# Splitting 28 slabs of the first expert table during the input projection instead of 36 during the merge products

## The edit

The 36 early splits beside the merge and query maps are taken out; 28 are done beside the input map, one with each slab from the 9th to the 36th. The parked slabs are now all four of seven quads, the first 28 slabs of the tiles (the first tile and eight slabs of the second); every later slab is split in place. The raw and split buffers of the early splits lie in `act_buf` during the input map, so that stage's small temporaries move to other homes, and its column of ones is written later. Semaphores are merged (also four pairs in the group norm, left out here), and in the last stage `g2row` shares a freed buffer.

```diff
--- before.py
+++ after.py
@@ -101,7 +101,6 @@
     scores_d = nc.dram_tensor("scores_scratch", (NT, P, 16 * NK), F32, kind="Internal").ap()
     x2_d = nc.dram_tensor("x2_scratch", (NT, P, D), F32, kind="Internal").ap()
     act_d = nc.dram_tensor("act_scratch", (NK, P, NLAT), F32, kind="Internal").ap()
-    pre_d = nc.dram_tensor("split_scratch", (4 * KC + 4, 2, P, D), F16, kind="Internal").ap()
     wgt_d = nc.dram_tensor("wgt_scratch", (P, NLAT // WB, NK * WB), F32, kind="Internal").ap()
 
     with ExitStack() as top:
@@ -126,9 +125,10 @@
         Q_UP, Q_U = M_END // 4, M_END // 4 + KC
         PLAIN, LEAD = 4, 32
         QA = Q_U + LEAD // 4
-        PRE_AT = (6, 22)
-        NPRE = sum(4 * KC - n for n in PRE_AT)
-        QE = QA + NPRE // 2
+        PRE_IN, PRE_AT = 8, (4 * KC, 4 * KC)
+        NPRE = M_END - PRE_IN + sum(4 * KC - n for n in PRE_AT)
+        QE = QA + NPRE // 4
+        pre_d = nc.dram_tensor("split_scratch", (NPRE, 2, P, D), F16, kind="Internal").ap()
 
         def two_power(link, total, tmp, inv, scale):
 
@@ -171,12 +171,12 @@
             @staticmethod
             def pre(q, b):
 
-                return b >= 2 and isinstance(q, int) and QA <= q < QE
+                return isinstance(q, int) and QA <= q < QE
 
             @staticmethod
             def turn(q, b):
 
-                if b < 2 or not isinstance(q, int) or q <= QA:
+                if not isinstance(q, int) or q <= QA:
                     return q
                 return QA if q < QE else q - (QE - QA)
 
@@ -193,8 +193,10 @@
             @staticmethod
             def pairs(q, g):
 
-                sl = 4 * (q - Q_UP) + 2 * g if isinstance(q, int) and q < Q_U else -1
-                return [sl + 2 - n if sl >= n else 0 for n in PRE_AT]
+                if not isinstance(q, int) or q >= Q_U:
+                    return {}
+                sl, first = (4 * q + 2 * g, {2: PRE_IN}) if q < Q_UP else (4 * (q - Q_UP) + 2 * g, {0: PRE_AT[0], 1: PRE_AT[1]})
+                return {k: sl + 2 - n for k, n in first.items() if sl >= n}
 
             @staticmethod
             def scales(q):
@@ -214,7 +216,7 @@
             def load_pre(self, sp, q, b):
                 sp.wait_ge(self.sem("product", b), q)
                 for n, half in enumerate((self.hi[b], self.lo[b])):
-                    sp.dma_start(half[:, :, :].rearrange("p k m -> p (k m)"), pre_d[2 * (q - QA) + b - 2, n]
+                    sp.dma_start(half[:, :, :].rearrange("p k m -> p (k m)"), pre_d[4 * (q - QA) + b, n]
                                  ).then_inc(s(f"pre_ld{b}"), 16)
 
             def square(self, act, q, b):
@@ -222,37 +224,30 @@
                 n = self.turn(q, b)
                 act.wait_ge(self.sem("loaded", b), 16 * n + 16)
                 act.wait_ge(self.sem("total", b // 2), n)
-                act.wait_ge(self.sem("square", (b + 3) % 4), n + 1 if b else self.turn(q, 3))
-                if b == 0 and self.pre(q - 1 if isinstance(q, int) else q, 3):
-                    act.wait_ge(self.sem("square", 1), q)
-                if b == 2:
-                    act.wait_ge(self.sem("square", 1), q + 1)
+                act.wait_ge(self.sem("square", (b + 3) % 4), n + 1 if b else n)
                 nc.scalar.activation(self.junk[:], self.raw[b][:], ACT.Square, accum_out=self.ssq[:, self.col(b)]
                                      ).then_inc(self.sem("square", b), 1)
 
             def total(self, pe, q, g):
                 n, early = self.turn(q, 2 * g), self.pairs(q, g)
-                w = 2 + 2 * sum(e > 0 for e in early)
+                w = 2 + 2 * len(early)
                 pe.wait_ge(self.sem("square", 2 * g), n + 1)
                 pe.wait_ge(self.sem("square", 2 * g + 1), n + 1)
-                pe.wait_ge(self.sem("scaled", 1 - g), q + 1 if g else self.turn(q, 2))
-                if g == 0 and isinstance(q, int) and self.pre(q - 1, 2):
-                    pe.wait_ge(self.sem("scaled", 0), q)
-                for k, e in enumerate(early):
-                    if e:
-                        pe.wait_ge(s(f"pre_sq{k}"), e)
+                pe.wait_ge(self.sem("scaled", 1 - g), n + 1 if g else n)
+                for k, e in early.items():
+                    pe.wait_ge(s(f"pre_sq{k}"), e)
                 nc.tensor.matmul(self.total_ps[g][:, 0:w], ones[:], self.ssq[:, 6 * g:6 * g + w],
                                  start=True, stop=True).then_inc(self.sem("total", g), 1)
 
             def scale(self, dve, q, g):
                 n, early = self.turn(q, 2 * g), self.pairs(q, g)
-                w = 2 + 2 * sum(e > 0 for e in early)
+                w = 2 + 2 * len(early)
                 c = slice(6 * g, 6 * g + w)
                 dve.wait_ge(self.sem("total", g), n + 1)
                 for b in (2 * g, 2 * g + 1):
                     dve.wait_ge(self.sem("split", b), n)
                     dve.wait_ge(self.sem("inverse", b), self.inverses(n))
-                for k, e in enumerate(early):
+                for k, e in early.items():
                     if e > 4:
                         dve.wait_ge(s(f"pre_kept{k}"), e - 4)
                         dve.wait_ge(s(f"pre_split{k}"), e - 4)
@@ -621,17 +616,21 @@
                     w_ukv = sb(c1, "w_ukv", [P, 2, 512])
                     sin_t = sb(c1, "sin_t", [P, NLAT])
                     csil = sin_t[:, 0:KC * 32].rearrange("p (k c) -> p k c", k=KC)
-                    kr_past = act_buf[0:ROPE, 5, NLAT:NLAT + PAST]
-                    sq, sqb, kr_new = act_buf[:, 0, :], act_buf[:, 7, :], act_buf[0:ROPE, 7, :]
-                    var, root, r, t = (act_buf[:, k, :] for k in (1, 2, 3, 4))
-                    ckv_out = act_buf[:, 3, 0:P + ROPE]
-                    t1, t2 = act_buf[:, 5, 0:NLAT], act_buf[:, 6, 0:NLAT]
-                    v_junk = act_buf[:, 0, 0:256].bitcast(BF16)
+                    var, root, r, t = wrk
+                    sq, sqb = (flat_v[:, k * N:(k + 1) * N] for k in (4, 5))
+                    kr_new, kr_past = flat_v[0:ROPE, 6 * N:7 * N], flat_v[0:ROPE, 7 * N:7 * N + PAST]
+                    t1, t2, ckv_out = flat_v[:, 0:NLAT], flat_v[:, N:N + NLAT], flat_v[:, 3 * N:3 * N + P + ROPE]
+                    v_junk = sin_t[:, 0:256].bitcast(BF16)
+                    flat_a = act_buf[:, :, :].rearrange("p k n -> p (k n)")
+                    PRAW = 3
+                    pre_raw = [flat_a[:, b * D:b * D + D] for b in range(PRAW)]
+                    pre_hi, pre_lo = ([flat_a[:, PRAW * D + (2 * k + b) * D // 2:PRAW * D + (2 * k + b + 1) * D // 2].bitcast(F16)
+                                       for b in (0, 1)] for k in (0, 1))
                     ps_mod = pb(c1, "ps_mod", [P, NMOD, 2])
                     ps_n = pb(c1, "ps_n", [P, 2, 512])
                     banks = [pb(c1, f"win_ps{b}", [P, 2, 512]) for b in (0, 1)]
-                    ps_tot = pb(c1, "win_tot", [P, 4])
-                    lin.ps, lin.total_ps = banks, [ps_tot[:, 0:2], ps_tot[:, 2:4]]
+                    ps_tot = pb(c1, "win_tot", [P, 8])
+                    lin.ps, lin.total_ps = banks, [ps_tot[:, 0:4], ps_tot[:, 4:8]]
                     nq, gq = M_END // 4, M_GATE // 4
                     total = ps_n[:, 0, 400:400 + KC]
                     block = c1.enter_context(nc.Block())
@@ -641,14 +640,26 @@
                             for b in range(4):
                                 slab(q, b, min(2, nq - 1 - q))
 
+                    def pre_slab(sl):
+
+                        return sl - PRE_IN if PRE_IN <= sl < M_END else None
+
                     @block.gpsimd
                     def _(pool):
                         nc.gpsimd.memset(k_h[QK:QK + 1, :, :], 1.0).then_inc(s("k_ones"), 1)
                         pool.wait_ge(s("k_ones"), 1)
-                        pool.wait_ge(s("n1_split"), KC)
-                        for kt in range(NALL // P):
-                            nc.gpsimd.memset(v_all[:, kt, :, 1, :], 1.0).then_inc(s("v_ones"), 1)
-                            pool.wait_ge(s("v_ones"), kt + 1)
+                        for sl in range(PRE_IN, M_END):
+                            p = pre_slab(sl)
+                            pool.wait_ge(s("pre_split2"), p + 1)
+                            for k, half in enumerate((pre_hi, pre_lo)):
+                                pool.dma_start(pre_d[p, k], half[p % 2]).then_inc(s(f"pre_st2{p % 2}"), 16)
+                            if sl == 24:
+                                pool.wait_ge(s("q_rope_read"), 4)
+                                pool.wait_ge(s("kh_rope"), 2 * HEADS)
+                                pool.wait_ge(s("st_kv"), 32)
+                                for kt in range(NALL // P):
+                                    nc.gpsimd.memset(v_all[:, kt, :, 1, :], 1.0).then_inc(s("v_ones"), 1)
+                                    pool.wait_ge(s("v_ones"), kt + 1)
 
                     @block.sync
                     def _(sp):
@@ -667,20 +678,27 @@
                         for b in range(3):
```

(82 more changed lines are left out.)

## What the kernel has to compute

```python
h = _modulate(_rmsnorm(x, norm_mix[l]), sh1, sc1)
qn, qr, ckv, kr, rq, rk, rv, rg, ga, gb = _project(h, w_in[l], ...)        # input map, 36 slabs of 128 columns
attn = _mla_attend(...); ret = _retention(...)
x = x + g1 * ((sigmoid(ga) * (attn @ w_up_a) + sigmoid(gb) * (ret @ w_up_b)) @ w_o)   # merge maps: 8 + 8 slabs
h = _modulate(_rmsnorm(x, norm_ffn[l]), sh2, sc2)
q = h @ wq                                                                   # query map: 16 slabs
s1, s2 = q1 @ keys1, q2 @ keys2;  e, g = the 16 best pairs per head, softmax # routing
a = gelu(einsum('nd,nhkd->nhk', h, peer_u[e]))                               # first table
x = x + g2 * einsum('nhk,nhkd->nd', g * a, peer_v[e])                        # second table
```

## Where the time went without the edit

| what | value |
|---|---|
| time, median of 3 runs | 2460.02 us (2456.89 to 2460.76) |
| span of the profiled execution | 2465.3 us |
| busy over the span | PE 92%, DVE 75%, ACT 49%, POOL 16% |
| input map, 145 to 200 us | PE 55.00 of 55 us, DVE 32.58, ACT 19.98 |
| input map, 300 to 335 us | PE 35.00 of 35 us, DVE 9.12, ACT 19.25 |
| merge and query maps, first matmul at 615.3 us, last at 888.4 us; PE busy by 20 us from 700 | 19.78, 18.81, 14.38, 9.18, 20.00, 18.52, 19.19, 18.38, 20.00 us |
| first-table stage | first matmul at 917.2 us, last at 1762.0 us |
| picks transposed (L2308) for the first and the last tile | 1132.5 us, 1548.5 us |
| PE waits for the picks (VectorE) at L2308, 1000 to 1720 us | 11.7 us in 4 |
| all waits of DVE, 1130 to 1500 us | 5.8 us |
| VectorE's scale steps, 1290 to 1380 us | L135 155 ns, L137 170 ns, L138 166 ns |

### Its profile

How to read it: one execution, slowest core, us unless ns; L and a number is a source line. 1 busy time by engine, 2 the same in 40 slices (tenths; PEclk the granted TensorE clock), 3 DMA queues, 4 the chain that set the end, 5 groups by cost and what they waited for, 6 DMA issues and landing times. The chain is left out here.

```text
span 2465.3 us, 33937 instructions
## 1 busy us (share of the span) xinstructions
PE 2272.4 (92%) x12012; PEld 1254.1 (51%) x12012; DVE 1854.1 (75%) x4139; ACT 1202.4 (49%) x1659; POOL 400.9 (16%) x339
## 2 busy tenths in 40 slices
PE   6899998896887989899999999998999999999997
PEld 3477675442665664444655555564444444444443
DVE  2554416445676746789999999894599999999999
ACT  1433433235566815544444444455765555555553
POOL 0000000000010200021222222341022222222220
PEclk9799998998997999999999999999999999999999
DMA  9421221000865944466776878999688887787771
GB/s 393 183 79 60 93 74 62 18 18 1 332 190 179 334 162 147 148 222 224 241 284 236 303 240 270 324 342 384 235 318 302 307 294 293 290 300 297 291 302 69
DMA packets 179532, 544.95 MB, mean 221 GB/s; under 512 B 16672, under 2 KB 50240, under 8 KB 171712
## 3 DMA queue, kind: packets, MB, share of 16 engines
q1 hardware_dynamic: 105808, 315.00, 36.1%
q0 software_dynamic: 42624, 153.11, 17.1%
q10 hardware_dynamic: 30960, 75.07, 7.8%
HBM read 440.80 MB, written 102.32 MB: 220 GB/s over the span
## 5 line engine op out<-in xcount | busy, mean ns | idle before, releaser
L302 PE MATMUL u_ps<-h_hi,lin_hi 128*128 128x512 f16 x1024 | 394.2, 385 | 9.2 <-PEq L74 9.2
L302 PE MATMUL u_ps<-h_lo,lin_hi 128*128 128x512 f16 x1024 | 393.5, 384 | 0.0
L302 PE MATMUL u_ps<-h_hi,lin_lo 128*128 128x512 f16 x1024 | 392.8, 384 | 0.0
L284 DVE SCALAR_TENSOR_TENSOR lin_lo<-lin_raw,lin_wsc,lin_hi 128x1024 f16<-128x1024 f32 x160 | 205.1, 1283 | 179.2 <-ACT lin_hi L278 179.1
L278 ACT ACTIVATE lin_hi<-lin_raw,lin_wsc 128x1024 f16<-128x1024 f32 x160 | 183.1, 1146 | 264.9 <-DVE lin_wsc L138 196.0
L1899 POOL DMA_INDIRECT row<-u_rows_dram,picked x128 | 177.1, 1383 | 658.3 <-DVE dot_junk L2077 474.6
L1836 POOL DMA_INDIRECT row<-v_dram,picked x128 | 177.6, 1388 | 533.0 <-DVE acc L2428 449.6
L2539 PE MATMUL y_ps<-region 128*128 128x512 f16 x512 | 194.0, 379 | 1.4 <-PEq L1840 1.4
L2541 PE MATMUL y_ps<-lin_hi,lin_raw 128*128 128x512 f16 x512 | 194.0, 379 | 0.0
L2541 PE MATMUL y_ps<-region 128*128 128x512 f16 x512 | 194.0, 379 | 0.0
L2540 PE MATMUL y_ps<-lin_lo,lin_raw 128*128 128x512 f16 x512 | 194.0, 379 | 0.0
(11 more groups left out here) (392 smaller groups left out, 4410.0 us busy)
## 6 DMA issues: line engine op xcount, KB each, us to landing
lin_raw<-w_all_dram SPq DMA_DIRECT2D x160, 512.0 KB, 3.9
act_scratch<-activated ACTq DMA_DIRECT2D x128, 256.0 KB, 4.5
wgt_scratch<-region ACTq DMA_DIRECT2D x64, 512.0 KB, 6.4
region<-v_dram SPq DMA_DIRECT2D x15, 2048.0 KB, 7.5
oh_buf<-v_dram SPq DMA_DIRECT2D x15, 2048.0 KB, 7.6
proj<-w_mod_dram SPq DMA_DIRECT2D x16, 1536.0 KB, 13.0
region<-wgt_scratch SPq DMA_DIRECT2D x16, 1024.0 KB, 9.2
region<-act_scratch SPq DMA_DIRECT2D x16, 1024.0 KB, 14.9
```

The costliest lines, as they stand in the source:

```text
L284: nc.vector.scalar_tensor_tensor(out=self.lo[b][:], in0=self.raw[b][:], scalar=self.wsc[:, self.col(b)], in1=self.hi[b][:], op0=ALU.mult, ...
L302: last = nc.tensor.matmul(self.ps[b % 2][:, half, 0:ts.stop - ts.start], w_[:, kc, :], x_[:, kc, ts], start=(j == 0 and kc == 0), stop=(j ...
```

## A guess before measuring

The prediction took VectorE as saturated in the first-table tiles and TensorE as the input map's bound. Its terms, +21 - 13 + 5 = +13 us, gave 2473 us, range 2455 to 2490.

## Measured

The kernel now needs 0.80% more time.

| | kernel before | changed kernel |
|---|---|---|
| time, first batch | 2458.45 us (4 runs, 2456.70 to 2460.76) | 2478.2 us (4 runs, 2474.94 to 2488.46) |
| ratio, first batch | | 1.0080, 95% interval 1.0052 to 1.0109 |
| time, a later batch | 2460.43 us (20 runs) | 2474.11 us (9 runs) |
| ratio, later batch | | 1.0058, 95% interval 1.0039 to 1.0077 |

The change makes the kernel slower, by 14 us in the batch with more runs. The first profile after (span 2486.6 us) is of the slowest of its four executions, so its stages stand beside those of the later profile (span 2475.3 us). The profile before (span 2465.3 us) is of an execution some 7 us longer than the medians, since a time is 1.7 to 1.9 us more than its span; so a stage's difference is good to a few us only.

A forecast was written before the change was run, and what follows sets the result against it.

The forecast's parts named there:

- +21 in the first-table stage: Whole first-table stage: two middle intervals +13 us each, last tile +1, first tile and lead -6, together +21 us.
- -13 in the merge and query maps: Merge and query maps: 5.3 us of early-square waits, most of 4.4 us for evictions, and lighter DMA load give -13 us.
- +5 in the input map: TensorE-bound input map: one more slab's 2.19 us of ScalarE and 1.28 us of VectorE fits, with short stalls, +5 us.
- VectorE sets the length of a tile: First-table tiles: VectorE is saturated, so load it gains between two transposes of the picks lengthens that tile, then 138.7 us.
- The price of a low half with its share of the scale chain: Per quad losing two parked slabs, VectorE gets two 1.283 us low halves and a 0.49 us scale chain, about 3.4 us.
- The two long intervals: Second to third and third to fourth transpose: nearly five such quads each, +16 us each, counted as 13 after slack.
- The last tile and the tail: End of the first-table stage: VectorE has slack in the last tile, so it costs only +1 us.
- The lead and the first tile: Start of the first-table stage, without any split: becomes TensorE-bound and wins only pick waits, about 3 us each, -6 us.

## Review

### Why the prediction was right, and where a step was off

The forecast was 2473 us, 13 us slower, from three terms: +21 in the first-table stage, -13 in the merge and query maps, +5 in the input map. The kernel came out slower by 14 us in the batch with more runs (2474.11 against 2460.43) and by 20 in the first. The sum held; the terms were +17, -17 to -20, and +14 to +19, so two were off by a few us and one by a factor of three. That the sum came so near is in part luck: the stage was priced 4 us too high and the saving 4 to 7 us too low, and the input map, 9 to 14 us too low, made up for both.

Below, an interval of the tiles runs from one transposition of the picks to the next (20 slabs). The changed kernel has two profiles: a first one, of the slowest of its four executions, and a later one.

**The two main causes.** The parked slabs in one block cost the first-table stage 10.1 us, and the early low halves, placed ahead of short chains in VectorE's program, cost the input map 11.3 us. The 8 slabs that are no longer parked cost 6.6 us more and the rest of the input map's added work 2 to 3, while the merge and query maps gave back 17 to 20. With the slabs spread and the low halves moved behind the chains the kernel took 2456.22 us, against 2474.11 for the changed kernel and 2460.43 for the kernel before on the same chip.

**The first cause: 28 parked slabs in a row, in a stage where VectorE and TensorE need almost the same time.** In the kernel before, the first interval lasted 138.5 us, TensorE was busy for 136.3 of them and VectorE for 130.5, with hardly a wait on either side (the other two 139.0 and 138.1). Two parked slabs in every four held that balance. With all four parked in seven quads, VectorE had 14 us less to do in the first interval, of which only 4.3 came back, since TensorE became the bound (busy for all of the 134.2 us). In the second and third intervals it had 12.6 and 14.3 us more to do, and these grew from 139.0 to 152.9 and from 138.1 to 154.6 us: slack in one tile isn't saved for the next. VectorE can't run ahead past the picks of the next tile: in the first interval it stood for 11.1 us before their softmax, whose exponentials ScalarE makes only behind the eviction of a slab that TensorE hadn't finished. Three runs show this cause. With the same 28 slabs spread two to a quad, the intervals were 139.1, 139.0 and 147.1 us and the stage 10.1 us shorter. With eight dot products of VectorE moved from the second and third tile to the first, ScalarE's work unchanged, these two shrank by 5.5 and 6.0 us, the first stayed at 134.2, and the wait of 11.1 us in it was gone. With no parked slabs at all, measured once, every interval was 154 us and the stage 897.6: against this, 28 slabs in a row save 36.1 us (1.3 each) and 28 spread ones 46.2 us (1.65 each).

**The steps that held.** That VectorE sets the length of a tile was read from its 47.9 busy us in windows of 50 together with its waits (5.8 us in 370), and from TensorE's wait at every transposition of the picks. TensorE's higher busy share, 50.00 of 50, would have pointed the other way. The Trainium skill, "Perfetto Trace Analysis", section "Identifying the Most-Contended Engine", says that TensorE's matmul busy share is a poor measure of how near it is to its limit, and that occupancy is the measure for VectorE; this trace agrees, since VectorE's 143.26 us of work filled an interval of 152.9 in which it waited for 3.8. The price of a low half with its share of the scale chain, put at 1.7 us, measured 1.56 ((154.1 - 138.5) / 10, all slabs of a tile split in place against half of them). The two long intervals were to get nearly ten more low halves each, and got 9 and 10; they were put at +13 each and measured +13.9 and +16.5. The last tile and the tail, put at +1, measured -1.

**The steps that were too small.** The lead and the first tile were to win only the waits for the picks, -6 us; they won 12.3 (207.9 + 134.2 against 215.9 + 138.5). The waits for the picks went as foreseen (4.3 and 2.1 us, now none); the rest came from TensorE's shorter waits ahead of the sums of squares in the lead (14.5 us before, 11.5 after) and from 2.1 us less of its own work in the first interval (136.3 against 134.2). The lead isn't without splits, as the prediction had it: its own 32 slabs are still split in place, and VectorE did 29 low halves there against 33. The merge and query maps were to win 13 us and won 17.2 in the first profile and 20.4 in the later one. The direction and the place were right: the up maps' fourth to seventh slabs fell from about 8 to 6.6 us each and four query slabs from 7.7 or more to 6.7. The waits of the norms hardly changed, but the stretch around the second norm was 3.2 us shorter.

**The step that failed, and the second cause: the input map.** The prediction said that one more slab costs ScalarE 2.19 and VectorE 1.28 us beside 6.4 us of TensorE's, and that this fits, for +5 us. On average it fits: VectorE was busy for 155 of 274 us afterwards, ScalarE for 161. But TensorE also has work in this map that hangs on short chains of VectorE (the latents' norms, the rotary steps, the evictions of the keys), and the early low half, 1.28 us and up to 0.7 us of waiting for its high half, had been put ahead of each link of these chains. TensorE waited 11.4 us for them and for one early square (2.8 + 2.5 + 2.5 + 1.2 + 1.1 + 0.7 + 0.6), and in the first profile the clock did most of the rest: the granted clock, 0.99 from 96 to 370 us in the kernel before, averaged 0.70 from 180 to 187 us, right after a gap of 2.8 us, which means time at 1.2 in place of 2.4 GHz. In the later profile it was 1.00 there after the same gap, and the map 5.3 us shorter. The Trainium skill, "TensorE: Matmul & The Clock Gate", section "Part 1: The HAM clock gate", describes a gate that halves the array's clock when the array has been idle; the first profile agrees, with 0.70 in that window and 0.89 from 260 to 275 us, around the next gaps; in the later one the gap of 2.8 us had no such effect. With the early low half moved behind the latents' steps, and nothing else changed, the map took 274.0 us instead of 285.3, and the kernel 2467.98 against 2462.83 us of the kernel before. With no early splits, but with all the moved temporaries and loads, it took 271.1. So of the 14 us in that map about 11 were order, and 2 to 3 the work itself.

**What stays open.** With the map's waits gone, the attention and retention stage behind it was 4 us longer than before in both runs with that order (251.1 and 251.2 us, granted clock 0.86, against 246.9 at 0.88 in the kernel before and 245.7 at 0.89 in the later profile of the changed kernel). Its instructions are the same. A short map alone doesn't bring this: with no early splits the map was the shortest, 271.1 us, and the stage behind it took 245.7 at 0.89. Whether the new order brings the lower clock, or two executions happened to have it, can't be told from one profile each. The stage with no parked slabs was 8 us longer than expected, mostly in the lead: 222.5 us up to the first transposition against 215.9 in the kernel before, with 36 low halves of VectorE in place of 33, which the expectation hadn't priced.

### What to carry to other kernels

Work that is taken off an engine at its limit is worth something only where that engine sets the pace: spread it as evenly as the stage's own sync points ask, not in one block. An average share of 60% says little on whether more work fits an in-order engine; look for the chains that another engine waits on, and put the added work behind their links. When a change moves work between three stages, price each on its own: here +17, -17 to -20 and +14 us hid behind a sum of +14.

### What the runs showed of the hardware

The clock made two profiles of the same kernel differ by 5.3 us in the input map (290.6 and 285.3 us) with the same waits to 0.1 us: 0.96 against 0.98 as the mean granted clock from 96 to 370 us. The difference in clock over these 274 us is worth 5.5 us. So one and the same gap of 2.8 us in TensorE's work can cost more than its length, and not in every execution: behind it the granted clock from 180 to 187 us was 0.70 in one and 1.00 in the other.
